# Attention slots of a hybrid encoder layer: next key tile's scores ahead of the present one's values

**Profile.** The page is one execution under the profiler, slowest core; times in us unless marked ns, Lnnn a source line. Parts: engine busy times, 40 slices in busy tenths (PEclk is TensorE's granted clock), DMA queues, the critical chain, the costliest instruction groups (busy, mean ns, idle before and its releaser), DMA issues.

```text
span 1306.4 us, 18889 instructions; the slowest of 8 cores (1289.7 to 1306.4 us)
## 1 busy us (share of the span) xinstructions
PE 1113.2 (85%) x5552; PEld 521.6 (40%) x5552; DVE 584.9 (45%) x1159; ACT 655.1 (50%) x1417; POOL 114.1 (9%) x134
## 2 busy tenths in 40 slices
PE   1847669897999979999999979999999996778996
PEld 0423334343444444434444444434444442323442
DVE  4236443546562253646553253637334335463402
ACT  2234644465764435576774445576676543252301
POOL 1001100100101100101100100101100000000110
PEclk9978959999999979999999989999999997898998
DMA  9976947856977897929878897838665776637994
GB/s 174 138 155 89 127 99 97 121 73 97 153 105 119 122 219 138 145 42 139 121 104 115 123 187 142 137 50 121 98 95 79 110 120 171 111 55 124 154 150 116
DMA packets 152385, 157.96 MB, mean 121 GB/s; under 512 B 26976, under 2 KB 144224, under 8 KB 152160
## 3 DMA queue, kind: packets, MB, share of 16 engines
q0 software_dynamic: 134304, 121.79, 66.2%
q1 hardware_dynamic: 17984, 34.97, 8.9%
HBM read 270.14 MB, written 9.51 MB: 214 GB/s over the span
## 4 chain that ended last, share of the span: by engine, by line
PE 61%; ACT 11%; DMA 11%; issue 8%; DVE 8%; ACTq 0%; DVEq 0%; SPq 0%; POOLq 0%
PE bank L535 60%; DMA wsl<-w_ff 2%; DMA arena<-x 2%; ACT arena L745 2%; ACT pt L802 2%; DMA wsl<-w_out 2%; DMA wcq<-w_in 2%; PE bank L545 1%; ACT junk L833 1%; DMA wsl<-w_mq 1%; DVE arena L924 1%; ACT rd L810 1%; ACT rd L809 1%; ACT rd L812 1%; DVE xres L1068 1%
## 5 line engine op out<-in xcount | busy, mean ns | idle before, releaser
L535 PE MATMUL bank<-actT,wsl 128*128 128x512 bf16 (+1 forms) x1728 | 407.1, 387 | 10.6 <-DMA wsl<-w_ff 4.6
L535 PEld LDWEIGHTS bank<-actT,wsl 128*128 128x128 bf16 x1728 | 170.8, 100 | 209.4 <-issue 35.2
L535 PE MATMUL bank<-wsl,arena 128*128 128x512 bf16 x1024 | 233.9, 381 | 0.1
L802 ACT ACTIVATE pt<-bank,biasI 128x512 bf16<-128x512 f32 (+3 forms) x320 | 181.7, 620 | 92.0 <-PE bank L535 89.7
L535 PE MATMUL bank<-wsl,actT 128*128 128x512 bf16 x800 | 193.9, 392 | 6.5 <-DVE qz L967 1.6
L1084 DVE TENSOR_TENSOR arena<-f32p 128x512 bf16<-128x512 f32 x128 | 88.3, 691 | 147.6 <-ACT f32p L865 147.4
L802 ACT ACTIVATE pt<-bank,cch 128x512 bf16<-128x512 f32 (+1 forms) x224 | 105.6, 523 | 94.5 <-PE bank L535 94.4
L535 PEld LDWEIGHTS bank<-wsl,arena 128*128 128x128 bf16 x1024 | 99.5, 98 | 112.2 <-issue 2.1
L865 ACT ACTIVATE f32p<-bank 128x512 f32<-128x512 f32 x128 | 76.2, 597 | 112.2 <-PE bank L535 111.2
L535 PEld LDWEIGHTS bank<-wsl,actT 128*128 128x128 bf16 x800 | 78.9, 101 | 103.2 <-issue 22.5
L1130 POOL DMA_DIRECT2D wsl<-w_ff x64 | 56.2, 879 | 575.5 <-PE bank L535 575.5
(11 more groups left out here) (101 smaller groups left out, 954.3 us busy)
## 6 DMA issues: line engine op xcount, KB each, us to landing
wsl<-w_ff POOLq DMA_DIRECT2D x64, 1024.0 KB, 10.2
wsl<-w_in POOLq DMA_DIRECT2D x20, 1024.0 KB, 12.2
arena<-x SPq DMA_DIRECT2D x16, 512.0 KB, 8.0
xres<-x SPq DMA_DIRECT2D x16, 512.0 KB, 10.4
wsl<-w_out POOLq DMA_DIRECT2D x8, 1024.0 KB, 11.2
wsl<-w_mq POOLq DMA_DIRECT2D x8, 1024.0 KB, 14.2
wsl<-w_mo POOLq DMA_DIRECT2D x8, 1024.0 KB, 9.7
out<-xres SPq DMA_DIRECT2D x16, 512.0 KB, 5.0
```

The lines of the kernel that those rows point to most:

```text
L535: inst = eng.matmul(out, lhsT=l, rhs=r, start=(first and i == 0), stop=(last and i == len(pairs) - 1))
L802: eng.activation(out=ptile[tmp_of[u[1:]]][:, n0:n1], in_=bank_of(u)[:, n0:n1], func=AF.Exp, bias=bias, scale=1.0).then_inc(s["ac_ex"], 1)
```

**Timings so far.**

- time, median of 3 runs: 1307.39 us (1304.89 to 1446.12)
- profiled execution, its own time: 1308.02 us
- its span, slowest core: 1306.4 us (the eight: 1289.7 to 1306.4)
- TensorE busy: 1113.2 us, 85%
- ScalarE busy: 655.1 us, 50%
- VectorE busy: 584.9 us, 45%
- granted TensorE clock, means of the cores: 0.943 to 0.951 of full speed
- chain that ended last: PE 61%, ACT 11%, DMA 11%, issue 8%, DVE 8%

**Task.**

```python
def forgetting_attention(q, k, v, f_logit):
    ...
    c = jnp.cumsum(logf, axis=1).transpose(0, 2, 1)
    for i in range(S // Q_BLOCK):
        ...
        logits = jnp.einsum('bqhd,bkhd->bhqk', qb, kb).astype(jnp.float32) * scale
        logits = logits + c[:, :, q0:q1, None] - c[:, :, None, :q1]
        logits = jnp.where(causal[None, None], logits, -jnp.inf)
        p = jax.nn.softmax(logits, axis=-1).astype(v.dtype)
        outs.append(jnp.einsum('bhqk,bkhd->bqhd', p, vb))

def reference(...):
    h = rmsnorm(x, g_mix_pre[l]); proj = h @ w_in[l]   # fq fk fv f_logit cq ck cv
    y_fox = forgetting_attention(...)                  # causal, all keys so far
    y_chk = chunked_relpos_attention(...)              # own chunk of 64 and the 8 before
    y = jnp.concatenate([rmsnorm(y_fox, ...), rmsnorm(y_chk, ...)], axis=-1)
    x = x + rmsnorm(y @ w_out[l], g_mix_post[l])
    x = x + rmsnorm(memory_cross_attention(...), g_mem_post[l])
    x = x + rmsnorm(jnp.square(jax.nn.relu(rmsnorm(x, ...) @ w_ff1[l])) @ w_ff2[l], g_ff_post[l])
```

**Patch.** In every slot, the `sa` units of the present key tile are put into the list ahead of the `sb` units of the tile before it (and of `nm`, where that tile was its head pair's last). Nothing else is touched; `tables` derives banks, buffers and waits from the list.

```diff
     for cur in flat + [None]:
         units, hold = [], 0
+        if cur:
+            units += [("sa", J, cur[0], cur[1], e, cur[2]) for e in range(2)]
         if before:
             kind, m, j, last = before
             units += [("sb", J, kind, m, e, j) for e in range(2)]
             ...
                 units.append(("nm", J, kind, m))
                 hold = 2
-        if cur:
-            units += [("sa", J, cur[0], cur[1], e, cur[2]) for e in range(2)]
         if before and before[3]:
             if kind == "fox":
                 units.append(("pj", J, "cq", m))
```

**Outcome.** New time over old: 1.0066, so slower.

The changed kernel takes 1315.88 us (median of 4 runs, 1313.11 to 1317.93) against 1307.11 us before (4 runs). The ratio is 1.0066, with a 95% interval of 1.004 to 1.0092: slower by 8.8 us, small but clear of noise.

The account below looks back on a forecast made before the run. The prediction took TensorE to bound the kernel where the change acts. A 15 us loss at head-pair ends less a 12 us gain in back-to-back slots made it about 3 us slower: 1309 us, between 1297 and 1319.

Parts of the forecast that it names:

- The step at the pair ends: At 31 head-pair ends, normalisation behind the next pair's exponentials makes TensorE wait about 0.47 us each: 15 us lost.
- The step in slots that stand back to back: Where two attention slots adjoin, scores-first order hides part of TensorE's 37.4 us mask and exponential waits: 12 us gained.
- The rival ending of 1346 us: Thin fill behind pair ends exposes the whole 1.25 us at 31 ends, 39 us; slower by over 2% had chance 0.04.

**Why the prediction was right.**

The change puts the next key tile's scores ahead of the present tile's values in every attention slot. I forecast 3 us more than before, 1309 us; it was 8.8 us more (1315.88 against 1307.11 us, ratio 1.0066, interval 1.004 to 1.0092), inside the range and on the side forecast. The sum had two terms, a gain of 12 us and a loss of 15 us. Both mechanisms were shown, both terms were too small (18 and 27 us where each half of the change was run alone), and the two errors partly cancelled. That the total came within 6 us is in part luck.

**Main cause.** At the end of each head pair, ScalarE now takes the next pair's two exponentials (1.26 us) before the reciprocals of the finished pair, and the next pair's first values wait for the normalised sums. TensorE's wait for them went from 0.7 us in 2 waits to 20.8 us in 16 as the profile names them, and to 27.7 us in 22 with six that it names after a mask (core 3, which was the slowest before the change). With the old order put back at the pair ends alone, the kernel took 1294.84 us, 0.9852 of before (0.9825 to 0.988); with the new order at the pair ends alone, 1339.99 us, 1.021 of before (1.0188 to 1.0231); before was 1312.87 us on that chip. With the old order on ScalarE and VectorE only, and TensorE's list as changed, it took 1298.91 us, 0.9884 of before (0.9852 to 0.9915). So most of the cost is the order on the two engines behind TensorE. The changed kernel stands at 1.0066 of before, the one with all pair ends in the old order at 0.9852, some 28 us apart; about 4 of them are TensorE's own order (1298.91 against 1294.84 us) and some 24 that of ScalarE and VectorE, which were not told apart.

**The step at the pair ends, predicted at 15 us.** I took 0.35 us of slack from one pair end, 1.25 us of delay, 0.43 us given back, so 0.47 us at each of 31. At that same pair end 0.56 us was measured, and the kind of wait was right. The size was not: the one end was not typical, and the count was wrong. The order changes at 28 ends (seven in each of four blocks). At 22 of them the first values wait for the normalised sums, 27.7 us in all or 1.0 us for each of the 28; at most ends of the chunked attention the wait is 1.16 to 1.58 us, while at six ends there is enough fill and no wait. The new order at the pair ends alone cost 27 us. So this term was little more than half of what it should have been.

**The step in slots that stand back to back, predicted at 12 us of gain.** The scores-first order in all slots but those at pair ends gained 18 us when it was run alone, near the 19 us that I had first added up and then cut to 12. In the trace of the full change, the waits for the attention tile fell from 37.4 to 20.0 us (27.0 as the profile names them, less 7.0 that belong to the normalised sums), 17.4 us. Two parts make it up, each counted by the matmul that waits, so that they do not add up exactly: 9.4 us in ordinary slots (29.8 to 20.4 us ahead of scores and of all values but a pair's first), and 9.1 us of mask waits ahead of a pair's first values, which now wait for the normalised sums instead. The longest wait only moved: 6.35 us of a value matmul became 6.06 us of a score matmul. The pair of slots that I had priced at 0.3 us gave 0.16 us: before the change the first values of the pair waited 0.71 us and the second 0.20 us (0.91 in all), and after it the scores wait 0.55 and 0.20 us, 0.75 in all. As predicted, the wait moved from the values to the scores. These are the rows of core 3, timeline, before and then after:

```profile
920.74 0.38 PE L535 MATMUL bank<-pt,fv 128*128 128x512 bf16 x1 [0.71 <-ACT pt L802]
921.31 0.38 PE L535 MATMUL bank<-pt,fv 128*128 128x512 bf16 x1 [0.20 <-ACT pt L802]
```

```profile
922.74 0.38 PE L535 MATMUL bank<-qz,fkT 128*128 128x512 bf16 x1 [0.55 <-ACT pt L802]
...
923.32 0.38 PE L535 MATMUL bank<-qz,fkT 128*128 128x512 bf16 x1 [0.20 <-ACT pt L802]
923.54 0.59 PE L535 MATMUL bank<-pt,fv 128*128 128x512 bf16 x2
```

There are only two banks for scores, and each is free once its exponential is done. A third bank was not tried: the second MLP product holds the other four at once.

**The net.** Timed alone, the two halves are 18 us gained and 27 us lost, a net of 9 us beside the 8.8 us of the full change; the forecast had 12 and 15. The loss was 12 us too small and the gain 6 us too small, which leaves the error of 6 us. The waits of core 3 confirm the direction of each half and not its full size: they fell by 11.6 us in the kernel that gained 18 us, and rose by 23.5 us in the one that lost 27 us. The granted clock moved the same way (means of all cores: 0.951 and 0.942, against 0.947 before on that chip), so a part of the rest may be the clock; this was not isolated.

**The rival ending of 1346 us** priced the whole 1.25 us at 31 pair ends, 39 us, or 35 us at the 28 where the order changes. With only the pair ends changed the loss was 27 us, 0.97 us at each, which is nearer to this rival's 1.25 than to my 0.47. In the full change the ordinary slots give 18 us of it back, and so it did not come to that end.

**What to carry to other kernels.**

One list of work for all engines fixes the order on each of them. When a step is moved earlier to help one engine, look at what it now stands ahead of on the others: here scores ahead of values is worth 1.5% inside a head pair, and all of it is lost at 28 places where the exponentials get ahead of the sums that the next pair needs. Keep the order by engine, or make an exception at such ends. Price the slack at more than one place before multiplying, and count the places in the list that the program really builds.

**What the runs showed that I had not expected.**

A wait is sometimes named after the wrong instruction. Six waits of 1.16 or 1.17 us ahead of a head pair's first values are put down to a mask. In one of them, at 1016.82 us, that mask belonged to the slot behind and ended just as the matmul began, the masks that the matmul needed had been done for 3 us, and the normalising multiply had ended 0.26 us before it. Sorting waits by the waiting matmul gave 27.7 us where the profile's row for the normalised sums shows 20.8.

A long wait can cost clock as well. In the first block of the changed kernel one pair end waits 3.25 us, and the granted clock of the 6 us from 136 to 142 us is 0.80, and 0.91 in the 6 us after; in the kernel before it is 1.00 in both, with a wait of 2.42 us there. TensorE stood idle from 136.15 to 139.40 us; in steps of 0.5 us the clock reads 1.00 up to 139.5, 0.63 in the next step, 0.50 from 140.0 to 143.0 and 1.00 again from 143.5 on. Core 3, three stretches (us, then busy time and instructions of PE, PEld, DVE, ACT and POOL, PE clock, DMA share, GB/s), after and then before:

```profile
128.00:136.00 8.00, 6.52 (x50) 4.39 (x48) 3.74 (x12) 6.61 (x14) 0.51 (x1) 1.00 0.98 128
136.00:142.00 6.00, 2.75 (x13) 1.74 (x13) 4.05 (x8) 2.48 (x5) 0.36 (x1) 0.80 0.94 104
142.00:148.00 6.00, 5.77 (x38) 3.64 (x37) 1.87 (x6) 2.77 (x7) 0.88 (x1) 0.91 0.68 87
```

```profile
136.00:142.00 6.00, 3.39 (x25) 2.14 (x23) 4.72 (x11) 3.99 (x8) 0.87 (x1) 1.00 0.79 108
142.00:148.00 6.00, 5.44 (x36) 3.19 (x35) 1.80 (x7) 2.58 (x8) 0.88 (x1) 1.00 0.99 135
```

So the 0.80 and 0.91 are means of a part at 1.2 GHz (0.50) and a part at 2.4 GHz (1.00). The Trainium skill ("TensorE: Matmul & The Clock Gate", section "Part 1: The HAM clock gate") states that the array falls to 1.2 GHz when it has been idle and returns to 2.4 GHz when busy. By that rule a wait at a pair end can cost more than its own length; this stretch agrees. No run here isolates its share of the 8.8 us, and the mean granted clock of the eight cores is the same in both profiled executions, 0.948.
